# Forgetting attention's query-key products as three matmuls of rounded parts and remainders

## The chip, the cores and the metric

The kernel runs on one core of a Trainium2 chip. The metric is the device time of one execution in microseconds (us). Five engines matter: TensorE (PE: matmuls; PEld: its weight loads), VectorE (DVE), ScalarE (ACT), GpSimd (POOL) and SyncE (SP), which issues the weight loads from DRAM.

## The reference

A two-layer decoder trunk on x of 512 tokens by 1024. Layer 1's mixer is Forgetting attention (FoX), the part that the change touches:

```python
proj = hn @ fox_w_in                        # q, k, v of 16 heads x 64, and a gate for each head
log_f = log_sigmoid(fz + fox_b_f)
c = cumsum(log_f)                           # over the tokens
logits = einsum('bqhd,bkhd->bhqk', qb, k) * HEAD_DIM ** -0.5 + cq[..., None] - c[:, :, None, :]
logits = where(key_pos <= qpos, logits, -inf)
pr = softmax(logits)
out = einsum('bhqk,bkhd->bqhd', pr, v)
```

All inputs and results are float32.

## The kernel before

**Data types.** The dense products are made of float32r operands: an operand is rounded to float32r (`_hi`), its remainder is kept (`_lo`), and a product is three matmuls, hi·hi, lo·hi and hi·lo, summed in one PSUM bank. Weights come from DRAM into `w_raw`; ScalarE makes `w_hi` (`split_hi`, L450), VectorE makes `w_lo` (`split_lo`, L455: `w_raw` minus `w_hi`). There are two such sets, `slot` 0 and 1, and a job of a projection uses one. The attention's own products (`fox_q` with `fox_k`, and `fox_vt` with `fox_pt`) are plain float32 matmuls.

**The stage fox_1.** It goes over 8 pairs of heads in a software pipeline. `iteration(i)`, written once for each engine, projects pair i (24 groups of three matmuls on TensorE: groups 0 to 15 make q and k, groups 16 to 23 make v) and attends for pair a = i-1. Iteration 0 only projects, iteration 8 only attends (its groups begin the output projection instead); iterations 2 to 8 also multiply the values of pair i-2 (`times_values`). Pair i's two heads lie on partitions 0 to 63 and 64 to 127.

The logits of a pair are made in four units u = 0 to 3, of query block 3-u: unit 0 has 512 key columns, then 384, 256 and 128. For each unit TensorE's `logits(u)` makes both heads' products into banks 4 and 5; VectorE's `logits(u)` adds gates and mask (`fox_c`, `fox_cm`) and takes the maximum; ScalarE's `exponent(u)` follows; GpSimd divides by the sum (`fox_logit` times `fox_rcp`); TensorE's `transposes(u)` turn the result, into banks 6 and 7; ScalarE's `copy_pt(u)` copies it into `fox_pt`. `transposes(u)` waits until `copy_pt(u-1)` has emptied the banks.

**Orders.** All engines work strictly through their own queue, written by hand:
- TensorE: logits(0), groups 0-1, times_values, group 2, value_rows, groups 3-4, logits(1), groups 5-7, logits(2), groups 8-9, logits(3), groups 10-11, transposes(0), groups 12-14, transposes(1), groups 15-17, transposes(2), groups 18-20, transposes(3), groups 21-23.
- ScalarE, when the q and k job is done (behind group 15, `job_done`): w_hi for the next q and k weights (2048 columns; in iteration 7 those of the output projection, 1024), then copy_pt(2) and copy_pt(3); when the v job is done: w_hi of the next v weights (1024).
- VectorE, when the q and k job is done: fox_q (L2848) and fox_k (L2850) from PSUM, then w_lo for the next q and k weights. The next iteration begins with fox_v (L2831), w_lo for the v weights and logits(0).
- GpSimd, behind its four divisions: a DMA of the next pair's gates into `fox_c`, and then `fox_cm` (L2890), `fox_c` plus mask, 1024 columns, both in SBUF.

Group 0 waits for `w_ready`, which w_lo of the q and k weights sets. Ahead of iteration 1 TensorE turns the cumulated gates and waits for `fox_cq` (L2859).

Of the kernel before, what the change touches and what calls it, by code (L numbers as in the profile page):

```python
# [17 lines left out]
F32 = mybir.dt.float32  # L18
F32R = mybir.dt.float32r
ALU = mybir.AluOpType  # L20
# [3 lines left out]
P = 128  # L24
T = 512
# [80 lines left out]
def trunk(nc, dram, out, stages=STAGES):  # L106

    ctx = ExitStack()
    with ctx:
# [3 lines left out]
        def sem(name):  # L113
            return ctx.enter_context(nc.semaphore(name))
# [66 lines left out]
        def at(kib):  # L181

            offset[0] = int(kib * 1024)

        def view(name, shape, dt=F32):
            with ExitStack() as s:
                if offset[0]:
                    s.enter_context(nc.sbuf_tensor("ahead_of_" + name, [P, offset[0] // 4], F32))
                t = s.enter_context(nc.sbuf_tensor(name, shape, dt))
            offset[0] += -(-4 * math.prod(shape[1:]) // 32) * 32  # L190
            return t
# [46 lines left out]
        fox_q = view("fox_q", [P, T])  # L238
        fox_k = view("fox_k", [P, T])
# [8 lines left out]
        fox_nmax = view("fox_nmax", [P, NB, 2])  # L248
        fox_sum = view("fox_sum", [P, NB, 2])
        fox_rcp = view("fox_rcp", [P, NB, 2])  # L250
        at(WORK)
        hb = view("hb", [P, 3 * RP, T + 8])
        lora_wa = view("lora_wa", [P, T])
# [68 lines left out]
        bank = [ctx.enter_context(nc.psum_tensor(f"bank{b}", [P, T], F32)) for b in range(8)]  # L322
# [22 lines left out]
        job_done = sem("job_done")  # L345
        banks_free = sem("banks_free")
# [55 lines left out]
        v_ready = sem("v_ready")  # L402
        vt_ready = sem("vt_ready")
        vt_copied = sem("vt_copied")
        qk_done = sem("qk_done")
        logit_ready = sem("logit_ready")
        max_ready = sem("max_ready")
# [111 lines left out]
        def root(act, norm):  # L519
            act.wait_ge(ms_ready, norm + 1)  # L520
            if norm:
                act.wait_ge(rinv_ready, norm)
            nc.scalar.activation(rms[:], bank[4][:], ACT.Sqrt, bias=eps_col[:],
                                 scale=1.0 / DM).then_inc(rms_ready, 1)
# [2018 lines left out]
        def fox_tensor(pe, st):  # L2543
# [9 lines left out]
            def iteration(i, project, attend, multiply):  # L2553
                n = i * 2 + (base + 1)
                a = i - 1
# [25 lines left out]
                def logits(u):  # L2581
                    if not attend:
                        return
                    if u == 0:
                        pe.wait_ge(banks_free, n - 1)
                        pe.wait_ge(logit_ready, a * (2 * NB)) if not isinstance(a, int) or a else None
                    else:
                        pe.wait_ge(logit_ready, a * (2 * NB) + 2 * u)
                    qb = NB - 1 - u
                    for h in range(2):  # L2590
                        rows = slice(h * HD, (h + 1) * HD)
                        mm = nc.tensor.matmul(bank[4 + h][:, 0:(qb + 1) * P],  # L2592
                                              fox_q[rows, qb * P:(qb + 1) * P],
                                              fox_k[rows, 0:(qb + 1) * P], start=True, stop=True)
                    mm.then_inc(qk_done, 1)

                def transposes(u):
# [30 lines left out]
                def value_rows():  # L2628
# [9 lines left out]
                                                 fox_v[:, b * P:(b + 1) * P], ident[:])  # L2638
                    mm.then_inc(vt_ready, 1)

                logits(0)
                groups(0, 2)
                times_values()
                groups(2, 3)
                value_rows()
# [20 lines left out]
            for b in range(NB):  # L2666
                mm = nc.tensor.transpose(bank[5][:, b * FOX_HEADS:(b + 1) * FOX_HEADS],
                                         fox_cum[:, b * P:(b + 1) * P], ident[0:FOX_HEADS, 0:FOX_HEADS])
# [8 lines left out]
            for kb in range(NB):  # L2677
                for h in range(2):
                    mm = nc.tensor.matmul(bank[6][h * HD:(h + 1) * HD, kb * P:T],
                                          fox_vt[:, kb, h * HD:(h + 1) * HD],  # L2680
                                          fox_pt[:, h, kb, kb * P:T], start=kb == 0, stop=kb == NB - 1)
            mm.then_inc(o_done, 1)

        def fox_scalar(act, st):
            norm = norms[st]
            base = jobs.phases[st + "in"][0]
            slot = base % 2
            y0 = DT * mixers[st]
            root(act, norm)

            act.wait_ge(z_neg_ready, 1)
            nc.scalar.activation(act_out[0:FOX_HEADS], other[0:FOX_HEADS], ACT.Exp).then_inc(z_exp_ready, 1)
            act.wait_ge(z_exp_ready, 1)
            nc.scalar.activation(prod[0:FOX_HEADS], act_out[0:FOX_HEADS], ACT.Ln,
                                 bias=ones[0:FOX_HEADS, 0:1]).then_inc(z_log_ready, 1)
            act.wait_ge(job_done, base + 1)
            split_hi(act, base + 2, slot, jobs.of(base + 2))

            def values_hi(a):
                act.wait_ge(o_done, a + 1)  # L2700
                nc.scalar.copy(y_hi[:, ds(a)], bank[6][:]).then_inc(y_hi_ready, 1)

            def iteration(i, project, attend, multiply, ahead_a, ahead_b):
                n = i * 2 + (base + 1)
                a = i - 1
                slot_a = (base + 1) % 2

                def exponent(u):
                    if not attend:
                        return  # L2710
                    qb = NB - 1 - u
                    at, cols = unit_cols(u)
                    for h in range(2):
                        act.wait_ge(max_ready, a * (2 * NB) + (2 * u + h + 1))
                        nc.scalar.activation(fox_logit[:, h, at:at + cols], fox_logit[:, h, at:at + cols],
                                             ACT.Exp, bias=fox_nmax[:, qb, h:h + 1],
                                             accum_out=fox_sum[:, qb, h:h + 1]).then_inc(exp_ready, 1)

                def copy_pt(u):
                    if not attend:  # L2720
                        return
                    qb = NB - 1 - u
                    for h in range(2):
                        act.wait_ge(pt_ready, a * (2 * NB) + (2 * u + h + 1))
                        nc.scalar.copy(fox_pt[:, h, 0:qb + 1, qb * P:(qb + 1) * P],
                                       bank[6 + h][:, 0:(qb + 1) * P].rearrange("p (k q) -> p k q", q=P)
                                       ).then_inc(pt_copied, 1)

                if project:
                    if not (isinstance(i, int) and i == 0):  # L2730
                        act.wait_ge(job_done, n)
                        split_hi(act, n + 1, 1 - slot_a, ahead_b)
                elif not project:
                    act.wait_ge(job_done, n)
                    split_hi(act, n + 1, 1 - slot_a, ahead_b)
                exponent(0)
                if multiply:
                    values_hi(a - 1)
                exponent(1)
                if attend:  # L2740
                    act.wait_ge(vt_ready, a + 1)
                    nc.scalar.copy(fox_vt[:], bank[7][:].rearrange("p (b c) -> p b c", b=NB)
                                   ).then_inc(vt_copied, 1)
                exponent(2)
                exponent(3)
                copy_pt(0)
                copy_pt(1)
                if project:
                    act.wait_ge(job_done, n + 1)
                    split_hi(act, n + 2, slot_a, ahead_a)  # L2750
                copy_pt(2)
                copy_pt(3)

            A, B = 2 * DT, DT
            out0, out1 = jobs.of(base + 1 + 2 * PAIRS), jobs.of(base + 2 + 2 * PAIRS)
            iteration(0, True, False, False, A, None)
            iteration(1, True, True, False, A, B)
            with act.Fori(2, PAIRS - 1) as i:
                iteration(i, True, True, True, A, B)
            iteration(PAIRS - 1, True, True, True, out0, B)  # L2760
            iteration(PAIRS, False, True, True, None, out1)
            values_hi(PAIRS - 1)

        def fox_vector(dve, st):
# [30 lines left out]
            def iteration(i, project, attend, multiply, ahead_a, ahead_b):  # L2795
                n = i * 2 + (base + 1)
                a = i - 1
# [48 lines left out]
                if project:  # L2846
                    dve.wait_ge(job_done, n + 1)
                    nc.vector.scalar_tensor_tensor(fox_q[:], bank[2 * slot_a][:], HD ** -0.5, rinv[:],  # L2848
                                                   ALU.mult, ALU.mult)
                    nc.vector.tensor_tensor(fox_k[:], bank[2 * slot_a + 1][:], rinv[:],  # L2850
                                            ALU.mult).then_inc(banks_free, 1)
                    split_lo(dve, n + 2, slot_a, ahead_a)

            A, B = 2 * DT, DT
# [300 lines left out]
```

## Time and profile before

| | |
|---|---|
| median of 3 runs | 2126.46 us (2125.49 to 2126.67) |
| span of the profiled execution, first to last instruction | 2125.2 us |
| the profiled execution's own time | not recorded; its span is 0.3 us under the fastest of the runs and 1.3 us under the median |
| mean granted TensorE clock | 0.998 of 2.4 GHz |
| TensorE busy | 2088.4 us, 98% of the span |
| VectorE, ScalarE, GpSimd busy | 1435.0, 852.2, 748.9 us |
| iterations 1 to 7 of the stage fox_1 | 1467.5 to 1646.0 us of the span, 25.50 us each |

A row of the timeline gives the start, the duration, the engine, the line, the operation with what it writes and reads, the shape and the count, and in brackets the idle time of the engine ahead of it with what ended it. A matmul of fp32r operands is shown as one record, one of fp32 as two. The ends of matmuls are modelled and overlap the next, so the distance of two starts is their cost. A row of the chain gives the start of a piece, its length and its instruction; pieces follow each other without overlap.

### The profile page before, as it was taken

To read this page: it belongs to the slowest core of one execution; us is meant where nothing else is said; L and a number is where in the kernel's file an instruction comes from. 1 tells how busy PE (TensorE), PEld (TensorE's weight loads), DVE (VectorE), ACT (ScalarE), POOL (GpSimd) and SP (SyncE) were. 2 spreads that over 40 slices of the span, in tenths; PEclk is the share of its full clock that TensorE was granted. 3 is DMA by queue.
4 is the path that set the end of the run, shared out by engine and by line. 5 is a ranking of instruction groups with operands and counts; after the bars stand their busy time and mean duration, and the time that the engine had idled before them with its cause. 6 is when DMAs were issued, how large, how long until landed. Compare 5 with 4: busy or idle time off the path is not lost.

```text
span 2125.2 us, 37888 instructions
## 1 busy us (share of the span) xinstructions
PE 2088.4 (98%) x15232; PEld 1808.2 (85%) x15232; DVE 1435.0 (68%) x1748; ACT 852.2 (40%) x1154; POOL 748.9 (35%) x646
## 2 busy tenths in 40 slices
PE   8999999999989999999999999999999999999998
PEld 6989898778887899999788898987776689998977
DVE  7847576679757866666778575766666677575774
ACT  6434243454233433333444243434444344343434
POOL 2333244546433214243443151433333322423343
PEclk9999999999999999999999999999999999999999
DMA  5333332321012334243342332424223232433332
GB/s 160 90 109 103 97 86 85 97 60 41 14 33 61 101 91 119 79 117 88 100 123 77 107 105 86 119 70 120 79 79 95 74 99 80 120 90 106 89 93 90
DMA packets 366507, 192.95 MB, mean 91 GB/s; under 512 B 11038, under 2 KB 363408, under 8 KB 366368
## 3 DMA queue, kind: packets, MB, share of 16 engines
q1 hardware_dynamic: 364128, 185.11, 31.0%
q0 software_dynamic: 2224, 5.86, 0.9%
q8 instruction: 103, 1.69, 0.3%
q14 instruction: 36, 0.29, 0.0%
q10 hardware_dynamic: 16, 0.00, 0.0%
HBM read 188.81 MB, written 2.13 MB: 90 GB/s over the span
## 4 chain that ended last, share of the span: by engine, by line
PE 89%; DVE 7%; ACT 2%; issue 1%; DMA 0%; ACTq 0%; POOL 0%; DVEq 0%; SPq 0%; POOLq 0%
PE bank L468 13%; PE bank L470 13%; PE bank L469 13%; PE bank L633 11%; PE bank L634 11%; PE bank L635 11%; PE bank L1914 3%; PE bank L2575 2%; DVE w_lo L458 2%; PE bank L2577 2%; PE bank L2576 2%; PE bank L1255 1%; PE bank L1257 1%; PE bank L1256 1%; PE bank L2592 1%
## 5 line engine op out<-in xcount | busy, mean ns | idle before, releaser
L458 DVE TENSOR_TENSOR w_lo<-w_raw,w_hi 128x2048 fp32r<-128x2048 f32 (+3 forms) x192 | 393.4, 2049 | 137.6 <-ACT w_hi L453 136.6
L453 ACT CAST w_hi<-w_raw 128x2048 fp32r<-128x2048 f32 (+3 forms) x192 | 281.6, 1467 | 387.2 <-PE bank L635 169.7
L619 POOL TENSOR_TENSOR sums<-w_raw 128x512 f32<-128x512 f32 x68 | 95.8, 1409 | 778.0 <-DMA w_raw<-in_ffn_w_gu_dram 520.4
L468 PE MATMUL bank<-h_hi,w_hi 128*128 128x512 f32 x704 | 275.4, 391 | 1.8 <-DVE w_lo L458 1.5
L469 PE MATMUL bank<-h_hi,w_lo 128*128 128x512 f32 x704 | 274.2, 389 | 0.0
L470 PE MATMUL bank<-h_lo,w_hi 128*128 128x512 f32 x704 | 274.1, 389 | 0.0
L975 DVE SCALAR_TENSOR_TENSOR x<-bank,x 128x512 f32<-128x512 f32 (+1 forms) x96 | 66.4, 691 | 166.5 <-PE bank L470 165.5
L468 PEld LDWEIGHTS bank<-h_hi,w_hi 128*128 128x128 f32 x704 | 132.1, 188 | 34.8 <-issue 4.8
L633 PE MATMUL bank<-t_hi,s_hi 128*128 128x256 f32 x544 | 154.4, 284 | 1.7 <-issue 1.7
L470 PEld LDWEIGHTS bank<-h_lo,w_hi 128*128 128x128 f32 x704 | 132.1, 188 | 27.6
L469 PEld LDWEIGHTS bank<-h_hi,w_lo 128*128 128x128 f32 x704 | 132.2, 188 | 26.2
L633 PE MATMUL bank<-xn_hi,w_hi 128*128 128x256 f32 x544 | 154.4, 284 | 0.0
L633 PE MATMUL bank<-t_hi,w_hi 128*128 128x256 f32 x544 | 154.0, 283 | 0.0
L634 PE MATMUL bank<-t_hi,w_lo 128*128 128x256 f32 x544 | 154.0, 283 | 0.0
L635 PE MATMUL bank<-t_lo,w_hi 128*128 128x256 f32 x544 | 153.9, 283 | 0.0
L634 PE MATMUL bank<-xn_hi,w_lo 128*128 128x256 f32 x544 | 153.9, 283 | 0.0
L635 PE MATMUL bank<-t_lo,s_hi 128*128 128x256 f32 x544 | 153.9, 283 | 0.0
L634 PE MATMUL bank<-t_hi,s_lo 128*128 128x256 f32 x544 | 153.9, 283 | 0.0
L635 PE MATMUL bank<-xn_lo,w_hi 128*128 128x256 f32 x544 | 153.9, 283 | 0.0
L468 PE MATMUL bank<-xn_hi,w_hi 128*128 128x512 f32 x328 | 129.7, 395 | 1.6 <-DVE w_lo L458 1.0
L470 PE MATMUL bank<-xn_lo,w_hi 128*128 128x512 f32 x328 | 127.8, 389 | 0.0
L469 PE MATMUL bank<-xn_hi,w_lo 128*128 128x512 f32 x328 | 127.7, 389 | 0.0
(390 smaller groups left out, 5444.5 us busy)
## 6 DMA issues: line engine op xcount, KB each, us to landing
w_raw<-in_ffn_w_gu_dram SPq DMA_DIRECT2D x176, 512.0 KB, 5.0
w_raw<-in_ffn_w_down_dram SPq DMA_DIRECT2D x128, 256.0 KB, 3.1
w_raw<-in_ffn_w_down_dram SPq DMA_DIRECT2D x64, 192.0 KB, 3.1
w_raw<-in_even_w_in_dram SPq DMA_DIRECT2D x40, 256.0 KB, 3.2
w_raw<-in_ple_w_gate_dram SPq DMA_DIRECT2D x16, 512.0 KB, 3.7
w_raw<-in_fox_w_in_dram SPq DMA_DIRECT2D x16, 512.0 KB, 5.0
w_raw<-in_even_w_out_dram SPq DMA_DIRECT2D x16, 256.0 KB, 3.4
w_raw<-in_fox_w_in_dram SPq DMA_DIRECT2D x16, 256.0 KB, 4.1
```

Source lines behind the costliest of these rows:

```text
L453: nc.scalar.copy(w_hi[slot][:, 0:tiles], w_raw[slot][:, 0:tiles]).then_inc(w_hi_ready, 1)
L458: nc.vector.tensor_tensor(w_lo[slot][:, 0:tiles], w_raw[slot][:, 0:tiles], w_hi[slot][:, 0:tiles].bitcast(F32), ALU.subtract).then_inc(w_r ...
L468: nc.tensor.matmul(dst, w[0], hi[:, k], start=k == 0, stop=False)
L469: nc.tensor.matmul(dst, w[1], hi[:, k], start=False, stop=False)
L470: last = nc.tensor.matmul(dst, w[0], lo[:, k], start=False, stop=k == tiles - 1)
L619: nc.gpsimd.tensor_tensor(sums[:, 0:4], w[:, 8:12], w[:, 12:16], ALU.add).then_inc(sums_made, 1)
L633: nc.tensor.matmul(dst, w[0][:, k], b[0][:, k], start=k == 0, stop=False)
L634: nc.tensor.matmul(dst, w[1][:, k], b[0][:, k], start=False, stop=False)
L635: last = nc.tensor.matmul(dst, w[0][:, k], b[1][:, k], start=False, stop=k == 3)
L975: return nc.vector.scalar_tensor_tensor(x[:, ds(j)], bank[2 * slot][:], 0.5, x[:, ds(j)], ALU.mult, ALU.add)
L1914: mm = nc.tensor.matmul(dst[of_chunk(c), at:at + C], lhsT(j, of_chunk(c)), rhs(j, of_chunk(c)), start=k == 0, stop=k == len(operands) - 1)
L2575: nc.tensor.matmul(dst, hi, xn_hi[:, k], start=k == 0, stop=False)
```

## The change

The queries and keys of a pair are split as the dense operands are: ScalarE copies `fox_q` and `fox_k` into float32r tiles `fox_q_hi` and `fox_k_hi`, VectorE subtracts these into `fox_q_lo` and `fox_k_lo`. A product of logits becomes three float32r matmuls for each head. ScalarE makes its two copies ahead of w_hi for the next q and k weights, VectorE its two subtractions ahead of w_lo for them. On TensorE groups 0 and 1 go ahead of logits(0), which now waits for `qk_ready`.

```diff
@@ trunk: tiles and semaphores
+        fox_q_hi = view("fox_q_hi", [P, T], F32R)
+        fox_q_lo = view("fox_q_lo", [P, T], F32R)
+        fox_k_hi = view("fox_k_hi", [P, T], F32R)
+        fox_k_lo = view("fox_k_lo", [P, T], F32R)
+        qk_made = sem("qk_made")
+        qk_hi_ready = sem("qk_hi_ready")
+        qk_ready = sem("qk_ready")
@@ fox_tensor: logits
                     if u == 0:
-                        pe.wait_ge(banks_free, n - 1)
+                        pe.wait_ge(qk_ready, a * 2 + 2)
@@
-                        mm = nc.tensor.matmul(bank[4 + h][:, 0:(qb + 1) * P],
-                                              fox_q[rows, qb * P:(qb + 1) * P],
-                                              fox_k[rows, 0:(qb + 1) * P], start=True, stop=True)
+                        dst = bank[4 + h][:, 0:(qb + 1) * P]
+                        q_hi, q_lo = [t[rows, qb * P:(qb + 1) * P] for t in (fox_q_hi, fox_q_lo)]
+                        k_hi, k_lo = [t[rows, 0:(qb + 1) * P] for t in (fox_k_hi, fox_k_lo)]
+                        nc.tensor.matmul(dst, q_hi, k_hi, start=True, stop=False)
+                        nc.tensor.matmul(dst, q_lo, k_hi, start=False, stop=False)
+                        mm = nc.tensor.matmul(dst, q_hi, k_lo, start=False, stop=True)
@@ fox_tensor: iteration
+                groups(0, 2)
                 logits(0)
-                groups(0, 2)
                 times_values()
@@ fox_scalar: iteration
                 if project:
-                    act.wait_ge(job_done, n + 1)
+                    for which, (hi, src) in enumerate(((fox_q_hi, fox_q), (fox_k_hi, fox_k))):
+                        act.wait_ge(qk_made, i * 2 + (which + 1))
+                        nc.scalar.copy(hi[:], src[:]).then_inc(qk_hi_ready, 1)
                     split_hi(act, n + 2, slot_a, ahead_a)
@@ fox_vector: iteration
                     nc.vector.scalar_tensor_tensor(fox_q[:], bank[2 * slot_a][:], HD ** -0.5, rinv[:],
-                                                   ALU.mult, ALU.mult)
+                                                   ALU.mult, ALU.mult).then_inc(qk_made, 1)
                     nc.vector.tensor_tensor(fox_k[:], bank[2 * slot_a + 1][:], rinv[:],
-                                            ALU.mult).then_inc(banks_free, 1)
+                                            ALU.mult).then_inc(qk_made, 1)
+                    dve.wait_ge(qk_made, i * 2 + 2)
+                    dve.sem_inc(banks_free, 1)
+                    for which, (lo, hi, src) in enumerate(((fox_q_lo, fox_q_hi, fox_q), (fox_k_lo, fox_k_hi, fox_k))):
+                        dve.wait_ge(qk_hi_ready, i * 2 + (which + 1))
+                        nc.vector.tensor_tensor(lo[:], src[:], hi[:].bitcast(F32), ALU.subtract).then_inc(qk_ready, 1)
                     split_lo(dve, n + 2, slot_a, ahead_a)
```

## Rows read from the trace of the kernel before

**Rows 1.** The page: busy time of the engines, and the chain's shares.
```profile
PE 2088.4 (98%) x15232; PEld 1808.2 (85%) x15232; DVE 1435.0 (68%) x1748; ACT 852.2 (40%) x1154; POOL 748.9 (35%) x646
...
PE 89%; DVE 7%; ACT 2%; issue 1%; DMA 0%; ACTq 0%; POOL 0%; DVEq 0%; SPq 0%; POOLq 0%
```

**Rows 2.** Busy time by engine in one iteration, then clock, DMA share, GB/s.
```profile
1518.50:1544.00 25.50, 25.50 (x129) 17.78 (x128) 16.04 (x33) 11.62 (x28) 8.45 (x10) 1.00 0.31 82
```

**Rows 3.** The chain: the four units of logits of one iteration.
```profile
1569.67 1.06 PE bank L2592 x4
...
1577.33 0.84 PE bank L2592 x4
...
1580.46 0.63 PE bank L2592 x4
...
1582.67 0.42 PE bank L2592 x4
```

**Rows 4.** Groups by shape in the stage: busy us, mean ns; the logits' records.
```profile
L2592 PE MATMUL bank<-fox_k,fox_q 64*128 64x512 f32 x32 | 9.0, 641 | 0.3 <-DVE fox_cq L2859 0.3
...
L2592 PE MATMUL bank<-fox_k,fox_q 64*128 64x128 f32 x32 | 3.9, 322 | 0.0
```

**Rows 5.** Timeline of TensorE: transposes(3), and the iteration's last dense matmul.
```profile
1567.22 0.38 PE L2611 MATMUL bank<-ident,fox_logit 128*128 128x128 f32 x2
...
1569.28 0.39 PE L2577 MATMUL bank<-xn_lo,w_hi 128*128 128x512 f32 x1
```

**Rows 6.** Timeline of TensorE in an FFN stage: dense matmuls of 256 columns.
```profile
100.23 0.28 PE L633 MATMUL bank<-t_hi,w_hi 128*128 128x256 f32 x1
100.35 0.28 PE L634 MATMUL bank<-t_hi,w_lo 128*128 128x256 f32 x1
```

**Rows 7.** The chain: eight transposes of 128 columns.
```profile
1584.68 0.87 PE bank L2611 x8
```

**Rows 8.** The chain: dense matmuls behind logits(0).
```profile
1570.73 0.43 PE bank L2575
1571.15 0.23 PE bank L2576
```

**Rows 9.** Timeline of TensorE: sliding-window logits, two matmuls a head.
```profile
407.03 1.14 PE L1281 MATMUL bank<-swa_k,swa_q 64*128 64x256 f32 x8
408.10 0.50 PE L1255 MATMUL bank<-xn_hi,w_hi 128*128 128x512 f32 x1
```

**Rows 10.** Timeline of ScalarE around the splits.
```profile
1563.61 1.92 ACT L453 CAST w_hi<-w_raw 128x2048 fp32r<-128x2048 f32 x1 [0.25 <-PE bank L2577]
1565.43 0.64 ACT L2725 COPY fox_pt<-bank 128x256 f32<-128x256 f32 x2
...
1569.79 1.04 ACT L453 CAST w_hi<-w_raw 128x1024 fp32r<-128x1024 f32 x1 [1.82 <-PE bank L2577]
```

**Rows 11.** Timeline of VectorE around the splits.
```profile
1563.53 0.69 DVE L2848 SCALAR_TENSOR_TENSOR fox_q<-bank,rinv 128x512 f32<-128x512 f32 x1 [3.86 <-PE bank L2577]
1564.14 0.68 DVE L2850 TENSOR_TENSOR fox_k<-bank,rinv 128x512 f32<-128x512 f32 x1
1565.56 3.97 DVE L458 TENSOR_TENSOR w_lo<-w_raw,w_hi 128x2048 fp32r<-128x2048 f32 x1 [0.74 <-ACT w_hi L453]
...
1570.86 1.23 DVE L458 TENSOR_TENSOR w_lo<-w_raw,w_hi 128x1024 fp32r<-128x1024 f32 x1 [0.47 <-ACT w_hi L453]
```

**Rows 12.** Timeline of VectorE: behind iteration 0, and in iteration 7.
```profile
1464.79 2.27 DVE L458 TENSOR_TENSOR w_lo<-w_raw,w_hi 128x2048 fp32r<-128x2048 f32 x1
1469.84 0.23 DVE L2859 COPY fox_cq<-bank 128x64 f32<-128x64 f32 x1 [2.78 <-PE bank L2667]
...
1641.23 3.45 DVE L458 TENSOR_TENSOR w_lo<-w_raw,w_hi 128x1024 fp32r<-128x1024 f32 x1
```

**Rows 13.** Timeline of GpSimd: fox_cm in iterations 4 and 7.
```profile
1564.99 2.39 POOL L2890 TENSOR_TENSOR fox_cm<-fox_c,causal 128x1024 f32<-128x1024 f32 x1 [3.29 <-DMA fox_c<-cum_dram]
...
1641.22 2.39 POOL L2890 TENSOR_TENSOR fox_cm<-fox_c,causal 128x1024 f32<-128x1024 f32 x1 [3.12 <-DMA fox_c<-cum_dram]
```

## The prediction

> **What bounds the kernel now.** I read the page first, for the busy shares and the chain that ended last; then the busy time of equal stretches of the Forgetting-attention stage; then the timeline of each engine in one iteration; last the groups by shape. On the page TensorE is busy for 98% of the span and holds 89% of the chain [rows 1]. In the stage every iteration takes 25.50 us and TensorE is busy for all of it, at a clock of 1.00 (the 2.4 GHz level) [rows 2]. So there is no idle time on TensorE into which anything could vanish: each matmul saved shortens the span, and each wait added lengthens it. What remains to ask of ScalarE, VectorE and GpSimd is only whether what TensorE waits for is in time, and with what slack.
>
> The profiled span is 2125.2 us, 1.3 us under the median of 2126.46. The stage's iterations repeat to 0.01 us, so I sum differences and add them to the median.
>
> **The products themselves.** A unit of logits is two fp32 matmuls (one a head, 64 partitions each), which the trace shows as four records. The chain gives 1.06, 0.84, 0.63 and 0.42 us for 512, 384, 256 and 128 columns [rows 3]: 0.21 fixed and 0.21 for each 128 columns. The mean record grows by 0.106 us for 128 columns (641 ns at 512 down to 322 at 128, in three equal steps) [rows 4]. Four records one after another would grow by 0.42, so they run as two pairs: the heads lie side by side on the two halves of the array. Before, a pair of heads costs 1.06+0.84+0.63+0.42 = 2.95 us an iteration.
>
> After, each head has three matmuls of one pass. Dense matmuls of this type follow each other by 0.23 us at 512 columns [rows 8] and 0.12 at 256 [rows 6]; I interpolate 0.175 for 384. For 128 columns in this type there is no row. From below: a 128-column transpose with its weight load takes 0.87/8 = 0.109 us [rows 7]. From above: the fp32 price, 0.21 a matmul, if the type gains nothing on so short an operand. I take 0.109, since it is what a 128-column load and stream cost where both are seen, and keep 0.21 for the range. With the heads still side by side: 4 x 0.21 fixed + 3 x (0.23+0.175+0.12+0.109) = 0.84+1.90 = 2.74 us. That saves 0.21 us an iteration, 1.7 us over eight; at the upper bound the last unit costs 0.63 instead of 0.33, and the eight lose 0.7 us.
>
> **The order.** Before, two dense groups lie between logits(0) and times_values(). The first dense matmul behind a product on part of the array takes 0.43 us of the chain, its followers 0.23 [rows 8]. After, logits(0) stands directly ahead of times_values(), and one such return to the whole array goes: 0.20 us, in the seven iterations that multiply, 1.4 us. I expect no extra cost for going from half the rows to half the columns; 0.1 either way stays in the range. Together the change saves 1.7+1.4 = 3.1 us (bounds 0.7 and about 4.4, the latter with no gap between matmuls).
>
> That the heads pair up though one head's records all stand ahead of the other's is best seen in the sliding-window stage. There four records of one head precede four of the other, all of 256 columns, and the eight take 1.07 us to the next dense matmul's start [rows 9]: four slots of 0.21 and the 0.2 fixed. Had only the last of one and the first of the other met, it would be seven slots, 1.7 us. So I keep three slots for the new products, and price five as a rival (D). The Trainium skill, page "TensorE: Matmul & The Clock Gate", section "Measured speedup vs the span model", has matmuls start and end in strict program order. By that rule only the third matmul of one head and the first of the other would run together here, and the sum would come to D's 2142 us instead of 2131.9; the trace of this kernel does not agree with it for fp32, and shows nothing for the new type on half the rows.
>
> **The splits: ScalarE.** Count from the start of fox_q on VectorE, 1563.53. Before, ScalarE starts w_hi for the next query and key weights at 0.08, runs 1.92, then does copy_pt(2) from 1.90 to 2.54 [rows 10]. transposes(3) on TensorE needs copy_pt(2); TensorE reaches it at 3.69 [rows 5], so 1.15 us of slack. After, ScalarE waits for fox_q (0.69) and copies fox_q_hi. Two weight copies took 1.92 for 2048 and 1.04 for 1024 columns [rows 10], so about 0.6 for 512: 0.75 to 1.36. fox_k_hi runs to 1.95, w_hi to 3.85, copy_pt(2) to 4.45. Queued behind these is copy_pt(2), and TensorE waits for it: transposes(3) is late by 4.45-3.69 = 0.75 us. In iteration 7 the weights ahead are only 1024 columns, w_hi ends 0.88 us sooner, and that wait is nothing.
>
> **The splits: VectorE.** Before, VectorE does fox_q, fox_k (to 1.29), and w_lo from 2.03 to 6.00 [rows 11]. That w_lo takes 3.97 us, beside 2.27 for the same shape in the first iteration, where GpSimd computed nothing meanwhile [rows 12]. The difference, 1.70, is nearly GpSimd's fox_cm (1564.99, 2.39 us long) as far as it overlaps (1.82) [rows 13]. In iteration 7 a w_lo of 1024 columns takes 3.45 instead of 1.23 while fox_cm covers it from its start [rows 12, 13]. So an instruction with both inputs in SBUF stands still behind fox_cm. fox_q and fox_k read PSUM; the added fox_q_lo and fox_k_lo read two SBUF tiles, like w_lo. Their price is bounded by 0.6 us from below (w_lo grows 1.04 from 1024 to 2048 columns [rows 11, 12]) and 0.69 from above; I take 0.65.
>
> After, the VectorE queue is: fox_q_lo from 1.39, fox_k_lo, w_lo, with fox_cm (1.46 to 3.85) taking its turn among them. Before, the gap between 1.29 and 2.03 was free; after, it is free only to 1.39. Sum: 1.39 + 2 x 0.65 + 2.27 + 2.39 = 7.35 us, whoever of the two comes first. w_hi (3.85) is there in time. Before, w_lo ended at 6.00 and TensorE needed it at 7.1, behind logits(0). After, TensorE wants it first, at 5.98 (0.23 behind its last dense start [rows 5]), because logits(0) has gone behind groups(0, 2). **This is what is late.** TensorE arrives at 6.73 (5.98 + 0.75 of ScalarE's wait) and gets w_lo at about 7.3, plus 0.1 for a weight load that is now exposed. The two waits are in one path, not added: 1.4 us in total an iteration, of which 0.75 is ScalarE's and 0.65 VectorE's. Lower bound 0.75 (w_lo in time), upper 1.6.
>
> How often: iterations 1 to 6, whose next group needs 2048 columns of weights, 6 x 1.4 = 8.4 us. In iteration 7 w_lo is half as long; from fox_cm's start at 1641.22 [rows 13] it takes 2.39+1.3+1.23 to 1646.1, and TensorE is there at 1569.51 + 3 x 25.50 = 1646.0: 0.1 us. In iteration 0 fox_cm is not yet running and TensorE waits for fox_cq until 1470.07 [rows 12]; w_lo ends near 1469.75: nothing. qk_ready itself comes by 5.1 at the latest, and logits(0) asks at 8.8: covered. VectorE's own logits(0) found its operand waiting before (it was busy with the value weights' w_lo till 8.5); the product now comes at 2.3 us after the iteration's start, where VectorE was ready at 2.5: covered. The DMA of the next weights goes with w_ready, 1.4 us later, and has over 10 us to land: covered. The four views of SBUF cost no instruction.
>
> Sum: 2126.46 - 1.7 - 1.4 + 8.4 + 0.1 = 2131.9 us.
>
> **The rivals.**
> B, short operands at the old rate: as the forecast, but 128 columns cost 0.21 a matmul. Nothing in the trace speaks against it. +2.4: 2134.3 us.
> C, ends on the other side, not slower: w_lo is in time, because VectorE gets its two subtractions through before fox_cm and is not held again. For it: fox_cm starts 1.46 us behind fox_q, and fox_q_lo could at 1.39, so the first of the two might slip by; against it: whoever goes first, the other's time is only moved. Then only ScalarE's 0.75 stays: 4.5 - 3.1 = +1.4, 2127.9 us. It decides from the point where w_lo ends before 6.73. If that wait also vanished, -3.1 would be left, 2123.4 us.
> D, the heads don't lie side by side: five slots instead of three, 2 x 0.634 x 8 = +10.1: 2142 us. Against it: the eight records of [rows 9]. The skill's rule of program order, named above, gives this time.
> E, the wait is longer, since VectorE and GpSimd disturb each other's start: 1.6 to 1.7 us an iteration, 2133.5 us. It shares the forecast's mechanism.
>
> **How the numbers follow.** Forecast with E 0.50, B 0.23, C 0.17, without any wait 0.04, D 0.06. A measurement of this kernel tells 0.2%, 4.25 us, from no change. Slower by more: B, D and most of the forecast (its own range is 2130 to 2134, the bound 2130.7), together 0.62. Within: C and the lower end of the forecast, 0.34. Faster by more needs all savings at their upper bound and no wait: 0.04. The range runs from 2127.0 (C with a larger saving) to 2137.0 (B with E and the bound of 0.1 on the change of halves); it leaves out D and the case without a wait.
>
> **What would show it.** In the changed kernel's trace: a unit of 512 columns at 0.9 us in the chain and six records in three pairs (D: five starts apart); 128 columns at 0.54 (B: 0.84); the first dense matmul's 0.43 gone ahead of times_values; transposes(3) idle 0.75 us behind ScalarE's fox_pt and the next iteration's first dense matmul idle 0.65 behind w_lo, six times; iterations of 26.4 us for 25.50. If w_lo ends within 6.7 us of fox_q's start, or copy_pt(2) within 3.7, my stalls are wrong; if fox_q_lo runs at full speed beside fox_cm, so is the reason.

## The result, and the profile after

The changed kernel takes 2131.7 us (median of 18 runs), the kernel before 2126.43 beside it: ratio 1.0023, 95% interval 1.0017 to 1.0029, or 5.3 us slower. The forecast was 2131.9. The spans of the two profiled executions are 2129.8 and 2125.2 us. One execution of experiment 1 (5277 us) and one of the kernel before (11742 us) lie far outside all others and are left out of the comparisons. The rest of this section compares the parts of the sum.

The page of the changed kernel, busy time and chain (for [rows 1]): TensorE is busy for exactly as long as before, and the chain has moved by two points from TensorE to VectorE and issue.
```profile
PE 2088.4 (98%) x15296; PEld 1813.7 (85%) x15296; DVE 1448.3 (68%) x1764; ACT 861.3 (40%) x1170; POOL 749.3 (35%) x646
...
PE 87%; DVE 8%; ACT 2%; issue 2%; DMA 0%; DVEq 0%; ACTq 0%; POOL 0%; POOLq 0%
```
The equal number is chance. In an iteration TensorE is busy for 25.49 us of 26.45, where it was 25.50 of 25.50 (below, and [rows 2]). It has 0.48 us less to do (0.28 by the products, 0.20 by the order, see below), but of its waits, 1.46 us by the starts, only 0.96 are shown as idle: the modelled end of the matmul ahead of a wait covers the rest. The span is what counts.

Two iterations of the stage (for [rows 2]) take 26.45 us each where they took 25.50:
```profile
1512.70:1539.15 26.45, 25.49 (x137) 18.33 (x136) 17.62 (x34) 12.73 (x30) 8.85 (x10) 1.00 0.29 78
1539.15:1565.60 26.45, 25.48 (x137) 18.32 (x136) 17.63 (x34) 12.73 (x30) 8.73 (x10) 1.00 0.30 82
```
The four units of logits in the chain (for [rows 3]), with what comes behind the first:
```profile
1574.59 0.44 PE bank L2602 x2
1575.03 0.23 PE bank L2603 x2
1575.27 0.23 PE bank L2604 x2
1575.49 2.30 PE bank L2632 x16
...
1580.52 0.38 PE bank L2602 x2
1580.90 0.17 PE bank L2603 x2
1581.07 0.18 PE bank L2604 x2
...
1583.53 0.32 PE bank L2602 x2
1583.85 0.12 PE bank L2603 x2
1583.96 0.12 PE bank L2604 x2
...
1585.70 0.26 PE bank L2602 x2
1585.97 0.11 PE bank L2603 x2
1586.08 0.11 PE bank L2604 x2
```
Each x2 is the two heads side by side. The units cost 0.90, 0.73, 0.56 and 0.48, together 2.67 us where four cost 2.95. Behind the first unit times_values follows at once; the two dense groups that lay between them, the first matmul of which cost 0.43 [rows 8], now stand ahead of logits(0).

TensorE's timeline at the end of an iteration (for [rows 5]) shows both waits:
```profile
1569.06 0.40 PE L2584 MATMUL bank<-xn_lo,w_hi 128*128 128x512 f32 x1
1570.02 0.43 PE L2621 MATMUL bank<-ident,fox_logit 128*128 128x128 f32 x2 [0.56 <-ACT fox_pt L2735]
1570.21 0.47 PE L2582 MATMUL bank<-xn_hi,w_hi 128*128 128x512 f32 x1
...
1572.15 0.40 PE L2584 MATMUL bank<-xn_lo,w_hi 128*128 128x512 f32 x1
1572.96 0.49 PE L2582 MATMUL bank<-xn_hi,w_hi 128*128 128x512 f32 x1 [0.41 <-DVE w_lo L465]
```
The dense matmul behind transposes(3) in the kernel before, whose transposes start at 1567.22 [rows 5]:
```profile
1567.36 0.48 PE L2575 MATMUL bank<-xn_hi,w_hi 128*128 128x512 f32 x1
```
The idle figures in brackets are short by the modelled end of the matmul ahead; by the starts, transposes(3) comes 0.96 us behind the last dense start where 0.23 is usual, and the dense matmul behind it 0.19 later where it was 0.14; group 0 comes 0.81 behind with 0.23 usual, and its second matmul 0.33 behind the first where 0.23 is usual, a weight load that is now exposed. That is 0.73+0.05 = 0.78 us and 0.58+0.10 = 0.68 us, 1.46 together.

What is late, on ScalarE, VectorE and GpSimd (for [rows 10, 11, 13]), counted from fox_q's start at 1565.60:
```profile
1566.33 0.62 ACT L2761 CAST fox_q_hi<-fox_q 128x512 fp32r<-128x512 f32 x1 [0.89 <-DVE fox_q L2860]
1566.92 0.62 ACT L2761 CAST fox_k_hi<-fox_k 128x512 fp32r<-128x512 f32 x1
1567.45 1.91 ACT L460 CAST w_hi<-w_raw 128x2048 fp32r<-128x2048 f32 x1
1569.26 0.64 ACT L2735 COPY fox_pt<-bank 128x256 f32<-128x256 f32 x2
```
```profile
1565.60 0.69 DVE L2860 SCALAR_TENSOR_TENSOR fox_q<-bank,rinv 128x512 f32<-128x512 f32 x1 [3.83 <-PE bank L2584]
1566.21 0.68 DVE L2862 TENSOR_TENSOR fox_k<-bank,rinv 128x512 f32<-128x512 f32 x1
1567.12 0.69 DVE L2868 TENSOR_TENSOR fox_q_lo<-fox_q,fox_q_hi 128x512 fp32r<-128x512 f32 x1 [0.23 <-ACT fox_q_hi L2761]
1567.73 2.89 DVE L2868 TENSOR_TENSOR fox_k_lo<-fox_k,fox_k_hi 128x512 fp32r<-128x512 f32 x1
1570.54 2.28 DVE L465 TENSOR_TENSOR w_lo<-w_raw,w_hi 128x2048 fp32r<-128x2048 f32 x1
```
```profile
1567.16 2.91 POOL L2907 TENSOR_TENSOR fox_cm<-fox_c,causal 128x1024 f32<-128x1024 f32 x1 [3.37 <-DMA fox_c<-cum_dram]
```
copy_pt(2) ends at 4.30 (4.45 forecast), w_lo at 7.22 (7.3 forecast). fox_q_lo, first by 0.04 us, runs at full speed, and GpSimd's fox_cm is 2.91 long instead of 2.39: what it waits shows in its length. Then fox_k_lo stands still behind fox_cm until 1570.07 and ends 0.55 later. The delay of w_lo, formerly in w_lo itself (3.97 us), now shows in fox_k_lo (2.89 for 0.69).

### The profile page after: what moved, and what is told of

Same layout as the page of the kernel before. It is cut to its first block, busy times and chain, and to the rows that moved or that the text cites. A ratio compares the mean times of both kernels' runs of the same rounds, so it can differ in the third digit from the quotient of the medians.

```text
span 2129.8 us, 38072 instructions
## 1 busy us (share of the span) xinstructions
PE 2088.4 (98%) x15296; PEld 1813.7 (85%) x15296; DVE 1448.3 (68%) x1764; ACT 861.3 (40%) x1170; POOL 749.3 (35%) x646
## 4 chain that ended last, share of the span: by engine, by line
PE 87%; DVE 8%; ACT 2%; issue 2%; DMA 0%; DVEq 0%; ACTq 0%; POOL 0%; POOLq 0%
PE bank L475 13%; PE bank L477 13%; PE bank L476 12%; PE bank L640 11%; PE bank L641 11%; PE bank L642 11%; PE bank L1921 3%; DVE w_lo L465 3%; PE bank L2582 2%; PE bank L2584 1%; PE bank L2583 1%; PE bank L1262 1%; PE bank L1263 1%; PE bank L1264 1%; ACT w_hi L460 1%
## 5 line engine op out<-in xcount | busy, mean ns | idle before, releaser
L465 DVE TENSOR_TENSOR w_lo<-w_raw,w_hi 128x2048 fp32r<-128x2048 f32 (+3 forms) x192 | 381.0, 1985 | 133.3 <-ACT w_hi L460 132.3
```

Of the source, the lines that this page charges most:

```text
L465: nc.vector.tensor_tensor(w_lo[slot][:, 0:tiles], w_raw[slot][:, 0:tiles], w_hi[slot][:, 0:tiles].bitcast(F32), ALU.subtract).then_inc(w_r ...
```

## The experiments

All are edits of the changed kernel. The times beside them are medians of interleaved runs, with the ratio to the kernel before.

**1. VectorE's queue turned.**
```diff
+                    split_lo(dve, n + 2, slot_a, ahead_a)
                     for which, (lo, hi, src) in enumerate(...):
                         dve.wait_ge(qk_hi_ready, i * 2 + (which + 1))
                         nc.vector.tensor_tensor(lo[:], src[:], hi[:].bitcast(F32), ALU.subtract).then_inc(qk_ready, 1)
-                    split_lo(dve, n + 2, slot_a, ahead_a)
```


> The changed kernel, with VectorE's queue turned: w_lo for the next q and k weights goes ahead of fox_q_lo and fox_k_lo; ScalarE's order is left. Theory (two waits in one path, 0.78 us by ScalarE, 0.68 by VectorE and fox_cm, in six iterations): w_lo now ends near 6.3 us behind fox_q's start, before TensorE is there at 6.75; only ScalarE's wait stays; 6 x 0.68 = 4 us under the changed kernel, about 2127.7 us. Rival (ScalarE's wait alone decides the path, VectorE's is its shadow): no difference to the changed kernel, 2131.7.

Measured: 2133.1 us, 1.0023 (1.0012 to 1.0034). Neither number; six of the seven executions lie between 2131.3 and 2134.5, one at 2126.1. The iterations did as the theory said: fox_q starts at 1543.73 and 1569.53, 25.80 us apart instead of 26.45. But between iterations 0 and 1 this kernel lost 5.4 us. Its VectorE timeline there:
```profile
1469.50 0.68 DVE L2869 TENSOR_TENSOR fox_q_lo<-fox_q,fox_q_hi 128x512 fp32r<-128x512 f32 x1
1470.10 2.83 DVE L2869 TENSOR_TENSOR fox_k_lo<-fox_k,fox_k_hi 128x512 fp32r<-128x512 f32 x1
1472.86 0.21 DVE L2876 COPY fox_cq<-bank 128x64 f32<-128x64 f32 x1
```
fox_k_lo meets the first fox_cm (GpSimd starts it at 1469.73), fox_cq is queued behind it, and all of TensorE waits for fox_cq. Its timeline, and the busy time in four stretches of 2 us (the clock is the last but two):
```profile
1473.12 0.80 PE L2582 MATMUL bank<-xn_hi,w_hi 128*128 128x512 f32 x1 [3.39 <-DVE fox_cq L2876]
1473.71 0.63 PE L2583 MATMUL bank<-xn_hi,w_lo 128*128 128x512 f32 x1
1474.14 0.63 PE L2584 MATMUL bank<-xn_lo,w_hi 128*128 128x512 f32 x1
```
```profile
1469.00:1471.00 2.00, 0.73 (x6) 0.32 (x4) 2.00 (x3) 1.56 (x2) 1.27 (x1) 1.00 0.03 9
1471.00:1473.00 2.00, 0.00 (x0) 0.00 (x0) 2.00 (x2) 0.77 (x1) 1.38 (x1) 0.63 0.91 252
1473.00:1475.00 2.00, 1.88 (x5) 1.49 (x6) 1.82 (x3) 0.00 (x0) 0.00 (x0) 0.50 1.08 276
1475.00:1477.00 2.00, 2.00 (x7) 1.17 (x7) 0.16 (x1) 0.00 (x0) 0.00 (x0) 0.50 0.21 32
```
Behind the idle time the granted clock is 0.50 (1.2 GHz), and dense matmuls follow each other by 0.43 us. Of the 5.4 us the longer wait is 3.1 (3.39 idle, where the changed kernel has 0.32); the other 2.3 go with the clock, which at half its rate for the 4.9 us from 1473.1 to about 1478 costs about 2.4, an estimate. The execution of 2126.1 us had a mean clock of 0.999 where the others had 0.996 to 0.998; it has no trace, so that it escaped the loss is likely and not shown. So the experiment held a second change that I had not seen. It is repeated without it.

**1b. The same from iteration 1 on.** `split_lo` goes ahead of the subtractions only where the iteration is not the first.

> VectorE's queue turned (w_lo ahead of fox_q_lo and fox_k_lo) in iterations 1 to 7 only; in iteration 0, where no transposes wait and fox_cq stands behind the subtractions, the changed kernel's order stays. Theory: the one-time loss of the first try (fox_cq late by 3.4 us, and half the clock behind it) is gone, the iterations take 25.8 us as they did there against the changed kernel's 26.45: about 2127.8. Rival (the turned queue costs in another place as well): 2130 or more.

Measured: 2127.2 us, 1.0005 (0.9996 to 1.0015). Iterations of 25.7 to 25.8 us, the wait for ScalarE's copy still there, none for w_lo, which ends 6.27 us behind fox_q's start. The theory holds; the rival of the first try, that VectorE's wait is only the shadow of ScalarE's, is out.

**2. ScalarE's queue turned.**
```diff
                 if project:
+                    act.wait_ge(job_done, n + 1)
+                    split_hi(act, n + 2, slot_a, ahead_a)
+                copy_pt(2)
+                if project:
                     for which, (hi, src) in enumerate(...):
                         act.wait_ge(qk_made, i * 2 + (which + 1))
                         nc.scalar.copy(hi[:], src[:]).then_inc(qk_hi_ready, 1)
-                    split_hi(act, n + 2, slot_a, ahead_a)
-                copy_pt(2)
```


> The changed kernel, with ScalarE's queue turned: w_hi and copy_pt(2) go ahead of fox_q_hi and fox_k_hi; VectorE's order is left, so fox_q_lo and fox_k_lo now wait for their hi parts until 3.2 and 3.8 us behind fox_q's start. Theory (one path, whose last link is w_lo): transposes(3) no longer waits, but w_lo still ends near 7.4, so the whole wait of 1.4 us moves to the next iteration's first group, and the time is that of the changed kernel, 2131.7 within 1. Rival (the two waits are added): 6 x 0.78 = 4.7 us less, 2127.0.

Measured: 2132.4 us, 1.0029 (1.0019 to 1.0038). The waits of TensorE by releaser in the stage, this kernel first, then the changed one:
```profile
PE bank L2582 <- DVE w_lo L465: 7.5, 6, 1.5
...
PE bank L2621 <- ACT fox_pt L2735: 1.1, 2, 0.6
```
```profile
PE bank L2621 <- ACT fox_pt L2735: 4.4, 8, 0.6
PE bank L2582 <- DVE w_lo L465: 2.4, 6, 0.4
```
ScalarE's six waits are gone (the two left are in the last iteration), and w_lo's have grown. The idle figures are again short by the modelled ends, 0.22 us for each of ScalarE's waits and 0.27 for each of w_lo's. With these, ScalarE's six were 4.7 us, and w_lo's went from 4.1 to 9.1: the whole wait is 9.1 us where it was 8.8. One path, not two waits added.

**3. Both queues turned.** The edits of 1 and 2 together.

> Both queues turned: w_hi, copy_pt(2), fox_q_hi, fox_k_hi on ScalarE, and w_lo, fox_q_lo, fox_k_lo on VectorE. Theory: transposes(3) doesn't wait, w_lo ends at 6.0 to 6.2 as in the kernel before, where TensorE now wants it at 5.98: 0.1 to 0.3 us a time. The savings of products (8 x 0.28) and of the order (7 x 0.20), 3.6 us, come out less about 1.2: 2124 us, under the kernel before. Rival (the splits cost more than their place in the queues, or the late fox_k_lo holds logits(0)): above 2126.5.

Measured: 2124.5 us, 0.9988 (0.9978 to 0.9997). As the theory has it. The order of the two queues is worth 7 us, and with it the change is a gain. The iterations take 25.02 to 25.49 us, 25.30 on average.

**4. No splits.** VectorE writes fox_q_hi and fox_k_hi from PSUM, `qk_ready` becomes `qk_made`, ScalarE's copies and VectorE's subtractions are taken out, and the lo operands are the hi tiles. The remainders are left out of the logits.

> The three products in the changed kernel's order, without any split: VectorE writes fox_q and fox_k from PSUM straight into the float32r tiles, and all three matmuls take these, so the remainders are left out of the logits. Theory: what is left is the saving of the products and of the order, 3.6 us, less the 0.1 to 0.3 us for which w_lo at its old time is late for group 0: 2124 us, as with both orders turned. Rival (the new products save nothing, and the changed kernel's loss is theirs too): 2126.5 or more.

Measured: 2124.0 us, 0.9988 (0.9979 to 0.9998). Experiments 3 and 4 differ by 0.5 us in the medians, less than these can tell, and by 0.2 us in the iterations (25.09 on average): well placed, the splits cost about 1.3 us in six iterations, where they cost 8.8 as the change placed them.

**5. logits(0) first again.** The lines `groups(0, 2)` and `logits(0)` change places.

> The changed kernel with logits(0) again ahead of groups 0 and 1 on TensorE, splits and products unchanged. Theory: w_lo (7.4 us behind fox_q's start) is wanted only behind logits(0), at 6.75+1.1 = 7.85, so VectorE's share of the wait, 0.68 us in six iterations, is gone; the return to the whole array ahead of times_values is back, 0.20 in seven. Net 4.1-1.4 = 2.7 us under the changed kernel: 2129.0. Rival (qk_ready is late for a logits(0) that is not behind two dense groups): 2131.7 or more.

Measured: 2128.7 us, 1.0013 (1.0003 to 1.0022), iterations of 25.97 us: 26.45, less the 0.68 of w_lo's wait, plus the 0.20 of the return to the whole array. Inside the iterations TensorE waits only for fox_pt. The two dense groups ahead of logits(0), which give the splits of q and k time that they don't need, take it from w_lo, which does.

**6. fox_cm held back.** GpSimd's fox_cm waits until w_lo for the next query and key weights is made.
```diff
                 pool.wait_ge(c_loaded, a * 16 + 16)
+                if not_first:
+                    pool.wait_ge(w_ready, a * 2 + (base + 4))
```


> The changed kernel, with GpSimd's fox_cm of pairs 1 to 7 held until w_lo for the next q and k weights is made; both queues of the splits as in the changed kernel. Theory (fox_k_lo stands still behind fox_cm for 2.2 us): fox_k_lo takes 0.7 instead of 2.9 us, w_lo ends near 6.1, before TensorE's 6.75; only ScalarE's wait stays, and fox_cm at 6.1 to 8.6 is in time for logits(0) on VectorE. 6 x 0.68 us under the changed kernel, 2127.7. Rival (what is late is the number of VectorE's instructions, not their contention): 2131 or more.

Measured: 2126.2 us, 1.0000 (0.9990 to 1.0009), iterations of 25.76 us: 0.69 less than the changed kernel's. VectorE:
```profile
1561.70 0.69 DVE L2860 SCALAR_TENSOR_TENSOR fox_q<-bank,rinv 128x512 f32<-128x512 f32 x1 [3.84 <-PE bank L2584]
...
1563.83 0.69 DVE L2868 TENSOR_TENSOR fox_k_lo<-fox_k,fox_k_hi 128x512 fp32r<-128x512 f32 x1
1565.49 2.29 DVE L465 TENSOR_TENSOR w_lo<-w_raw,w_hi 128x2048 fp32r<-128x2048 f32 x1 [0.97 <-ACT w_hi L460]
```
With the same queue and nothing of GpSimd's beside it, fox_k_lo takes 0.69 us and w_lo ends at 6.08. So the contention, not the number of instructions, made w_lo late. The median lies 1.5 us under the expectation; six times 0.69 explain 4.1 of the 5.5 us to the changed kernel, and the 0.25 of iteration 7 (below) is gone too (its next group starts 0.23 us behind the last matmul). The other 1.1 us are open. In the two profiled executions fox_q of iteration 0 starts at 1461.14 here and at 1463.01 in the changed kernel, 1.9 us apart ahead of anything that the edit touches, so a part of it is likely a difference between executions.

**7. The splits alone.** The matmuls are the two float32 ones of the kernel before; the split tiles are made and waited for, but not used.

> The changed kernel with the two float32 matmuls a unit of the kernel before in place of the six: the splits are made, where they were put, and wait for, but their results feed nothing. Theory: the six waits of 1.46 us stay (8.8), the order's saving stays (1.4), the products' saving (8 x 0.28) is gone: 2.2 us over the changed kernel, 2133.9. Rival (the products themselves cost time, the splits less): at or under the changed kernel's 2131.7.

Measured: 2133.4 us, 1.0036 (1.0022 to 1.0049), four iterations in the middle of 26.74 us, 0.29 more than the changed kernel's: the products' saving of 0.28. The first and the last measured from fox_q to fox_q take 26.44 and 26.57.

**8. Heads in turn.** The loop over the three products goes outside the loop over the heads.

> The changed kernel with the six matmuls of a unit issued head by head in turn (hi hi of head 0, of head 1, lo hi of head 0, and so on) instead of three of one head and three of the other. Theory (the two halves of the array each take their own matmuls, whatever the order in the queue): same starts, same 0.90 us for 512 columns, 2131.7 within 1. Rival (program order binds them, and the pairs in the changed kernel's trace are the profile's picture only): five slots become three, 8 to 10 us less, 2122 to 2124.

Measured: 2130.6 us, 1.0021 (1.0012 to 1.0031). Its chain has, for the four units:
```profile
1573.73 0.90 PE bank L2600 x6
...
1579.63 0.72 PE bank L2600 x6
...
1582.64 0.55 PE bank L2600 x6
...
1584.75 0.48 PE bank L2600 x6
```
The same within 0.01 us a unit. The median is 1.1 us under the changed kernel's, a little more than the expected 1, and far from the rival's 8 to 10. Of these two orders in the queue, for matmuls on different halves of the rows, neither costs more than the other.

**9. The version that the experiments point to.** Both queues turned, and `pool.wait_ge(qk_ready, a * 2 + 2)` ahead of fox_cm for pairs 1 to 7.

> Both queues turned, and fox_cm of pairs 1 to 7 held until the splits of query and key are made. Theory: w_lo ends at 4.4 us behind fox_q's start, the subtractions at 5.7, fox_cm runs from there to 8.1, and neither transposes(3) nor group 0 waits: iterations of 25.02 us (25.50 less 0.28 and 0.20), 3.6 us under the kernel before, 2123.0 to 2123.3. Rival (fox_cm is too late for VectorE's logits(0), or meets w_lo of the v weights): 2124.5, as without the hold, or more.

Measured: 2123.3 us, 0.9985 (0.9976 to 0.9994). fox_q starts at 1562.19 and 1587.14: iterations of 24.95 us. TensorE's waits inside the iterations are gone. Holding fox_cm back is worth 0.35 us an iteration here (25.30 to 24.95), 2.1 in six, where it was worth 0.69 with the queues unturned; the medians of 3 and 9, 1.2 us apart, don't tell it.

**10. The shortest unit in float32.** Experiment 9, and for `qb == 0` the matmuls of the kernel before.

> Both queues turned, fox_cm held back, and the unit of 128 columns made by the two float32 matmuls of the kernel before. Theory: that unit costs 0.42 in the chain in place of 0.48, the others keep their saving: 8 x 0.06 = 0.5 us under the kernel without this, 2122.8; too little to tell by the times, so read it in the iterations: 24.90 us for 24.95. Rival (a change of type between units costs a drain): iterations of 24.95 or more.

Measured: 2122.4 us, 0.9978 (0.9969 to 0.9987), iterations of 24.89 us (1561.36 to 1586.24), the unit 0.42. This is 3.9 us under the kernel before, and the fastest of all. Its distance to experiment 9 is not told by the medians, but by the iterations.

## Why the prediction was right

**The products.** Forecast 0.21 us saved an iteration, measured 0.28 (2.95 to 2.67). The difference is the unit of 128 columns: 0.48 against a forecast 0.54, its matmuls following each other by 0.11 us behind a first of 0.26. The open point, rival B, is settled: short operands of this type pay no float32 price (that would have been 0.84). The trace and experiment 7 (0.29) agree.

**The order.** Forecast 0.20 us in seven iterations. The chain shows the dense 0.43 gone and times_values at its old 2.30 straight behind the unit: no extra price for going from half the rows to half the columns.

**The heads side by side.** Held; rival D is out by the chain (0.90 us for 512 columns, three steps of 0.23 and not five) and by experiment 8. The Trainium skill's rule of strict program order ("TensorE: Matmul & The Clock Gate", section "The mechanism", not the section behind it, which the prediction names) doesn't fit this kernel in either type: by the rule three matmuls of one head queued ahead of three of the other would take five steps.

**ScalarE's wait.** Forecast 0.75, measured 0.78, with copy_pt(2) at 4.30 instead of 4.45; the wait ends a little later than the copy.

**VectorE's wait.** Forecast 0.65, measured 0.68. The reason, standing still behind fox_cm, was shown by experiment 6. The prediction took fox_q_lo at full speed beside fox_cm for a sign against that reason, and fox_q_lo did run at full speed (0.69). The sign was badly drawn: fox_q_lo had started 0.04 us ahead, fox_cm stood in its place (0.52 longer), and fox_k_lo behind it (2.2 longer); as the sum had it, the time was the same whoever came first. The lower bound of a subtraction's price was misread as well: w_lo's 1.04 for 1024 columns is 0.52 for 512, not 0.6; measured are 0.61 from start to start. The Trainium skill has the rule ("SBUF — State Buffer", section "Who interferes with whom"): a VectorE instruction with two SBUF inputs contends with a GpSimd instruction that reads SBUF, the ports that they share are an exclusive lock, and the order of issue decides who blocks. The rows agree: fox_cm starts 0.04 us behind fox_q_lo and is held for about as long as that one runs, then fox_k_lo for as long as fox_cm still runs. Rival C (the first gets by) failed just so: the first did get by, and the second paid.

**One path.** Shown by experiment 2, where the wait moved and did not shrink, and by 1b and 6, where w_lo's part alone fell off.

**The sum.** Six iterations at 1.46 are 8.8 us. In iteration 7 w_lo ends 6.07 us behind fox_q's start (6.1 forecast), and the next dense group starts at 1651.12, 0.38 behind the last matmul's start where 0.23 is usual, with 0.10 of weight load exposed: 0.25, where 0.1 was forecast. Together 9.0, less 8 x 0.28 = 2.2 and 7 x 0.20 = 1.4: 5.4, against 5.3 measured and 5.4 forecast. In the trace itself six iterations, from fox_q at 1486.35 to 1644.99, take 158.64 us for 153.00, 5.6 more; the parts give 5.9 for them, so they are right to 0.04 us an iteration. That the forecast meets the median to 0.2 us is luck: two of its errors, 0.5 us each, cancel (waits too small, products' saving too small), and the interval of the measurement is 2.6 us wide.

What the forecast did not see was in the experiments: the place of fox_cq in VectorE's queue, which cost the first try its result. The prediction had costed iteration 0 at nothing with w_lo ending at 1469.75, 0.3 us ahead of need; that thin cover should have been a warning for any edit of that queue.

## What to carry to other kernels

A cheaper product on a full TensorE is worth its difference only if the operand's preparation does not stand ahead of something that TensorE wants sooner: put new work into the queues of the helping engines behind what is due first, and compute for each queue when its last link is done. When an order is turned, look at the first pass of the pipeline separately. And ask of each VectorE instruction with two inputs in SBUF what GpSimd does at that moment; holding back one mask addition was worth 4 us here with the queues as changed, and 2 with both turned.

## What the runs showed of the hardware

- Float32r matmuls of 64 rows each, on the two halves of the array, run side by side, whether queued three and three or in turn (experiment 8): six of 512 columns in 0.90 us of the chain, which is three steps of 0.23 and 0.21 besides.
- A VectorE subtraction with both inputs in SBUF took 2.89 us instead of 0.69 when GpSimd's addition of 1024 columns was ahead of it, and 0.69 again when that was held back (experiment 6). The wait shows as a long instruction, not as idle time.
- At 128 columns a float32r matmul follows its like by 0.11 us, no less than a transpose with its weight load (0.109); so three of them (0.48) lose to two float32 ones (0.42, experiment 10).
- 3.4 us without a matmul were followed by a granted clock of 0.50 (1.2 GHz) for over 4 us (experiment 1); 3.1 us more of waiting cost 5.4.
